# Spreading the feed-forward units over the mixing steps by a share that is filled step by step, in a two-layer hybrid decoder step

## The edit

In `mixer`, for passes 2 and 3, the jobs do0 and do1 (the mLSTM's output gates) move from before the mLSTM's chunks to among them: do0 at the start of the loop's step c = 0, do1 at c = 1. For pass 3, `mprep` (a load of decode states) moves behind them, to c = 2. In `blend`, the dense work that was given ahead of what is due is remembered up to 1.0 only, what is due grows before a mixing step's fill and not after it, and the share of dense work for each unit of mixing weight is found by bisection, so that at most `spare` (3) of the feed-forward is left behind the mixer.

```diff
     else:
         o += take(q, 'cg0') + [('gnorm', q, 0)] + take(q, 'cg1', 'dv0') + [('gfin', q, 0)] + take(q, 'dv1')
-        o += [('gfin', q, 1), ('vt', q, 3), ('vt', q, 4)] + take(q, 'dq0', 'dq1', 'dk0', 'dk1', 'do0', 'do1')
-    o += [('mprep', q)] if b else []
+        o += [('gfin', q, 1), ('vt', q, 3), ('vt', q, 4)] + take(q, 'dq0', 'dq1', 'dk0', 'dk1') + (take(q, 'do0', 'do1') if q == 0 else [])
+    o += [('mprep', q)] if ahead else []
     o += [('mc', q, 0, 0), ('mc', q, 0, 1)]
     for c in range(NC):
+        o += take(q, f'do{c}') if c < 2 and q > 1 else []
+        o += [('mprep', q)] if c == 2 and q == 3 else []
         o += ([('mc', q, c + 1, 0)] if c + 1 < NC else []) + [('mden', q, c)] + ([('mc', q, c + 1, 1)] if c + 1 < NC else [])
...
-def blend(mix, ff, spare):
-
-    total = sum(WEIGHT.get(x[0], 1.0) for x in mix if x[0] not in DENSE)
-    time = sum(dense_time(x) for x in mix + ff) - spare
+def spread(mix, ff, share):
+
     out, due, given, ff = [], 0.0, 0.0, list(ff)
     for x in mix:
         if x[0] in DENSE:
@@ -152,12 +152,25 @@
                 out.append(ff.pop(0))
             given += dense_time(x)
         else:
+            due += share * WEIGHT.get(x[0], 1.0)
+            given = min(given, due + 1.0)
             while ff and (given < due or ff[0][0] not in DENSE):
                 given += dense_time(ff[0])
                 out.append(ff.pop(0))
-            due += time * WEIGHT.get(x[0], 1.0) / total
         out.append(x)
-    return out + ff
+    return out + ff, sum(dense_time(x) for x in ff)
+
+
+def blend(mix, ff, spare):
+
+    low, high = 0.0, 4.0
+    for _ in range(40):
+        share = (low + high) / 2
+        if spread(mix, ff, share)[1] > spare:
+            low = share
+        else:
+            high = share
+    return spread(mix, ff, low)[0]
```

## The program it belongs to

```python
def _layer(h, p_l, lst, w, lb, pos, wbuf, prompt):
    u = _rmsnorm(h, w['norm1_g']) @ w['w_in']
    (a_x, a_g, b_q, b_k, b_v, c_q, c_f, c_i, c_g,
     d_q, d_k, d_v, d_o, d_i, d_f) = jnp.split(u, SPLIT_IDX, axis=-1)
    ...  # y_a RG-LRU, y_b windowed attention, y_c HGRN2, y_d mLSTM, each of 256 columns
    y = _rmsnorm(hh, norm_g).reshape(bsz, t, GROUP_W) * jax.nn.sigmoid(do)   # the end of the mLSTM
    ...
    h = h + jnp.concatenate([y_a, y_b, y_c, y_d], axis=-1) @ w['w_out']
    f = _rmsnorm(h, w['norm2_g']) @ w['w_up']
    h = h + jnp.square(jax.nn.relu(f)) @ w['w_down']
    h = h + jax.nn.sigmoid(h @ w['w_ple_gate']) * (p_l @ w['w_ple_proj'])
```

## Baseline

| what | value |
|---|---|
| time, median of 3 runs | 2954.93 us (2953.14 to 2968.19) |
| the profiled execution's own time | 2952.48 us |
| its span | 2950.7 us |
| granted TensorE clock, mean | 0.975 |
| PE busy | 2810.9 us (95%) |
| PEld (weight loads) busy | 2482.4 us (84%) |
| DVE busy | 1567.8 us (53%) |
| ACT busy | 1120.0 us (38%) |
| POOL busy | 518.2 us (18%) |
| share of PE in the chain that ended last | 77% |

### Its profile

One profiled execution on the slowest core, in us unless ns is written; L12 is line 12 of the kernel. 1 busy time (PEld: TensorE's weight loads), 2 busy tenths in 40 slices (PEclk: granted clock), 3 DMA queues, 4 the chain that ended last, 5 costly groups with the idle time before them and its releaser, 6 DMA issues.

```text
span 2950.7 us, 44352 instructions
## 1 busy us (share of the span) xinstructions
PE 2810.9 (95%) x18264; PEld 2482.4 (84%) x18264; DVE 1567.8 (53%) x2702; ACT 1120.0 (38%) x1732; POOL 518.2 (18%) x506
## 2 busy tenths in 40 slices
PE   7989998899989999999999999999999999999999
PEld 6879876677777898889988988768889879999999
DVE  6647455556546655545544555555654553443444
ACT  6442345343343443343332435333333243322232
POOL 0004031013301430112200332000330033111011
PEclk9999999999999999999998999999999899999999
DMA  4322222232232422222221342222222134222332
GB/s 164 113 74 89 84 85 87 79 115 86 72 103 82 150 93 79 87 72 86 80 86 58 94 136 86 93 67 93 93 80 81 65 98 154 90 91 93 94 97 91
DMA packets 85721, 274.26 MB, mean 93 GB/s; under 512 B 9994, under 2 KB 10762, under 8 KB 85520
## 3 DMA queue, kind: packets, MB, share of 16 engines
q1 hardware_dynamic: 71312, 243.23, 26.4%
q10 hardware_dynamic: 14208, 28.18, 2.6%
HBM read 251.31 MB, written 20.06 MB: 92 GB/s over the span
## 4 chain that ended last, share of the span: by engine, by line
PE 77%; DVE 7%; ACT 4%; issue 2%; POOL 1%; ACTq 1%; DMA 0%; POOLq 0%; DVEq 0%; SPq 0%
PE pj L678 23%; PE pj L680 23%; PE pj L679 23%; PE pm L947 2%; DVE w_lo L1701 1%; PE pm L762 1%; DVE sl L1705 1%; ACTq L1248 1%; PE pm L1044 1%; ACT w_hi L1104 1%; DVE res L1705 0%; ACT sl L1302 0%; DVE wide L2137 0%; PE pm L856 0%; DVE relu L2320 0%
## 5 line engine op out<-in xcount | busy, mean ns | idle before, releaser
L678 PE MATMUL pj<-m_hi,w_hi 128*128 128x260 f32 (+1 forms) x2320 | 747.9, 322 | 13.5 <-DVE w_lo L1701 8.9
L679 PE MATMUL pj<-m_lo,w_hi 128*128 128x260 f32 (+1 forms) x2320 | 732.3, 316 | 0.0
L680 PE MATMUL pj<-m_hi,w_lo 128*128 128x260 f32 (+1 forms) x2320 | 732.3, 316 | 0.0
L678 PE MATMUL pj<-hid,w_hi 128*128 128x260 f32 (+1 forms) x1920 | 630.2, 328 | 20.5 <-DVE res L1705 7.3
L680 PE MATMUL pj<-hid,w_lo 128*128 128x260 f32 (+1 forms) x1920 | 620.1, 323 | 0.0
L1104 ACT ACTIVATE w_hi<-w_raw 128x1024 fp32r<-128x1024 f32 x428 | 447.8, 1051 | 381.7 <-PE pj L680 358.7
L1701 DVE TENSOR_TENSOR w_lo<-w_raw,w_hi 128x1024 fp32r<-128x1024 f32 x390 | 494.9, 1271 | 52.2 <-ACT w_hi L1104 52.1
L679 PE MATMUL pj<-hid,w_hi 128*128 128x260 f32 (+1 forms) x1536 | 494.6, 322 | 0.0
L678 PEld LDWEIGHTS pj<-m_hi,w_hi 128*128 128x128 f32 x2320 | 441.5, 190 | 51.2 <-DVE w_lo L1701 11.8
L679 PEld LDWEIGHTS pj<-m_lo,w_hi 128*128 128x128 f32 x2320 | 441.0, 190 | 32.0 <-issue 3.6
L680 PEld LDWEIGHTS pj<-m_hi,w_lo 128*128 128x128 f32 x2320 | 441.1, 190 | 29.0
(11 more groups left out here) (324 smaller groups left out, 3263.4 us busy)
## 6 DMA issues: line engine op xcount, KB each, us to landing
w_raw<-in_w SPq DMA_DIRECT2D x428, 512.0 KB, 3.5
out_e<-stage SPq DMA_DIRECT2D x23, 260.0 KB, 3.1
sl<-out_e SPq DMA_DIRECT2D x23, 260.0 KB, 4.0
out_y<-res ACTq DMA_DIRECT2D x16, 260.0 KB, 4.5
out_y<-res ACTq DMA_DIRECT2D x16, 256.0 KB, 4.5
x_b<-in_x SPq DMA_DIRECT2D x4, 520.0 KB, 13.7
res<-in_x ACTq DMA_DIRECT2D x8, 260.0 KB, 4.6
res<-out_y ACTq DMA_DIRECT2D x8, 260.0 KB, 4.7
```

Source lines behind the costliest of these rows:

```text
L678: pe.matmul(out, wh, hi[:, k, c0:c1], start=(k == 0), stop=False)
L679: pe.matmul(out, wh, lo[:, k, c0:c1], start=False, stop=False)
L680: last = pe.matmul(out, wl, hi[:, k, c0:c1], start=False, stop=(k == n - 1))
```

## Forecast, written ahead of the run

The prediction took PE to bound the kernel, losing time only where idle or at half clock. Its terms, 17 + 4.5 + 6 - 3 = 24.5 us, gave 2930 us, with a range of 2911 to 2951 us.

## Measured

The edit hardly moved the run time (-0.36%).

The changed kernel takes 2947.11 us (median of 7 runs, 2940.21 to 2950.67) against 2954.96 us before (2953.14 to 2968.19). The ratio is 0.9964, 95% interval 0.9946 to 0.9981: some 8 to 11 us faster, a third to some two fifths of the gain that I forecast. The profiled execution took 2947.11 us, its span is 2945.3 us.

A forecast was written before the change was run, and what follows sets the result against it.

The forecast's parts named there:

- 17 us of clock: Last mixer's chunks in passes 2 and 3: granted clock 0.83 would recover, 8.5 us each, 17 us in both.
- 4.5 us of waits in the last mixer's chunks: PE's idle of 2.20 us before the scores, with its twin in the other pass about 4.5 us, should go.
- 6 us of waits ahead of them: Units behind the q, k and cq jobs would fill PE waits there; 6 us of them counted as gain.
- thinner filling: Share for each mixing weight falls by some 15%, thinning the HGRN2 section; 3 us taken off the gain.
- the chunk term: Last mixer's chunks, passes 2 and 3: 17 us of clock plus 4.5 us of idle would be won.
- The term ahead of the chunks: Ahead of the last mixer's chunks: 6 us gained from waits behind jobs, less 3 us for the thinner share.
- The two waits that it names: Behind the q, k and the cq jobs PE waits once for 6.4 us and once for 4.1 us.
- pass 1 would stay as it was: Pass 1 has no jobs among its steps, so hardly a surplus to forget; no gain or loss was counted.

## Review

### Why the prediction was wrong

The forecast was 2930 us (24.5 us faster: 17 us of clock and 4.5 us of waits in the last mixer's chunks, 6 us of waits ahead of them, 3 us off for thinner filling); measured were 2947.11 us, 8 to 11 us faster, less than half of it. (A unit below is one piece of the feed-forward, an up or a down; the surplus is the dense work that was given ahead of what is due.)

The direction and the mechanism in the chunks were right. The main cause of the measured gain is the clock of PE in the chunks of the last mixer in passes 2 and 3. Before, six jobs stood in front of them and the first seven or eight chunk steps had no dense work between them; PE did some 2.4 us of small matmuls, waited 2.2 us for VectorE and then ran for 17 us at 1.2 GHz in pass 3, and in the same way in pass 2. In the changed kernel the granted clock of the 50 us stretches that stood at 0.83 rose to 1.00 and 0.97, and the time that the chunks take beside the dense work fell by 11.9 us, from 51.9 to 40.0 us. With the two jobs moved, the old blend kept and every unit at its old step the kernel took 2945.23 us, the same gain, and the clock stood at 1.00 and 0.97 in its chunks too. By the trace's clock records the half-clock time in the chunks fell from 34.2 to 5.3 us, and half of the difference is 14.5 us; the waits in them grew by 1.7 us, which leaves 12.8 us, near the 11.9 us. The Trainium skill (TensorE: Matmul & The Clock Gate, Terms) puts the cost of throttled time at that time multiplied by one minus the granted share of the clock, here a half. By that rule two stretches of 17 us cost 17 us, and two traces agree with it in their first 366 us, where PE's work is the same: 10.2 us more at half clock, 5.0 us more time.

The step that failed first is the size of the chunk term, 21.5 us: it measured 11.9 us. The clock gave 14.5 of the 17 us. The waits, which I had going to zero for 4.5 us, did not go: PE is idle for 6.3 us in the two chunk stretches, before it was 4.6 us. The wait of 2.2 us at the start of the chunks became a wait of the transposes that end a chunk's step, 3.2 and 2.4 us. I took it that a wait goes when any unit stands between the steps; here the two longest waits, of 3.2 and 2.4 us, were at steps with no unit right before them. With the jobs moved in the same way, but the surplus forgotten from the chunks on only, the chunks gave 20.4 us, PE was idle for 1.3 us in them, and the kernel took 2928.96 us.

The second, and the largest, is that I treated the two parts of the change as a sum of local effects. With the new blend and the jobs left where they were the kernel took 2920.70 us, 34 us faster, and 20.6 us of its gain lie ahead of the chunks, where the changed kernel gained 1.9 us. What the changed kernel lost against that is not the place of the two jobs: with the jobs among the chunks and every feed-forward unit where that kernel has it, it took 2922.92 us; with the jobs back and the units where the changed kernel has them, 2942.99 us. Two jobs taken out of the row of six change how much surplus is forgotten, thereby the share found by bisection (0.845 in place of 0.833 in pass 2, 0.682 in place of 0.665 in pass 3), and so the number of units at 53 of the 166 mixing steps ahead of the chunks, hundreds of microseconds before the jobs. In pass 3's attention this shows as 8.6 us of idle PE against 3.1 us. So the blend gained, and the same change's move of the jobs undid most of it through the share.

The term ahead of the chunks, 6 - 3 = 3 us, measured 1.9 us, and its parts were not as I had them. The two waits that it names fell from 6.4 and 4.1 us to 4.6 us and nothing, 5.9 us together. The thinner filling cost nothing in the HGRN2's chunks: the share fell by 9% and 11%, not by some 15%, and they took 44.2 us beside the dense work, before 44.1 us, with PE never idle and the granted clock at 1.00. The preparation of the HGRN2 in pass 3 gained 6.6 us (its wait of 4.1 us and some 10 us at half clock went), and what took it back were the units' new places elsewhere, 4.3 us of it in pass 3's attention. That the sum came near is luck.

The last is that pass 1 would stay as it was, as it holds no jobs whose surplus could be forgotten. The new blend lets what is due grow before a step's fill and not after it, and 61 of the 122 steps of pass 1 have another number of units before them. Between the same matmuls pass 1 took 183.6 us beside the dense work, before 180.0 us. Over eight kernels the mean was 183.0 us with the new blend there and 179.5 us with the old one, and with pass 1 put back alone the kernel took 2943.23 us; some 3.5 us of loss are likely, but the runs do not part them from no loss.

What is not settled: how much of the changed kernel's own 8 to 11 us comes from the jobs and how much from the units, as the kernel with its units and the jobs back gained as much; which of the units, moved by one step, does what in the attention of pass 3; and which part of the new blend (the forgotten surplus, what is due growing earlier, the share) gives the 34 us that it is worth alone. Neither of the last two was tried apart.

### What to carry to other kernels

Where filler work is laid among dependent steps by a rule with a running balance, any change to the list can change the place of every unit, ahead of the change too where the rule's share is fitted to the whole list; time the rule and the list apart, and crossed, before one is judged by both. Here the sum of the two was worth 8 us, one of them 34 us, and the other 9.4 us by itself and nothing on top of the first where the units stayed in place. A stretch in which PE did only small dependent matmuls cost clock as well as waits here; the granted clock of each stretch shows it, and two dense jobs in the middle were enough to keep it. In these runs a wait was filled by a unit at the step that waits: read from the waits which one that is.

### What the runs showed of the hardware

The clock fell at other places in two kernels whose PE does the same matmuls in the same order. All eight kernels have the same order in the first 366 us or so; from the start to the same matmul it took 366.1 us in the kernel before and 371.1 us in the one with the moved jobs alone, and the trace's clock records have 13.7 us and 23.9 us at half clock there. The difference of 10.2 us at half clock is 5.1 us of time, and the pair differs by 5.0 us. The same stretch by windows, the kernel before and then the moved jobs alone:

```profile
0.00:366.00 366.00, 335.35 (x2212) 289.72 (x2213) 218.32 (x406) 157.40 (x252) 37.70 (x70) 0.98 0.32 105
```

```profile
0.00:371.00 371.00, 339.87 (x2213) 293.96 (x2213) 218.37 (x406) 157.42 (x252) 37.69 (x70) 0.97 0.32 104
```

The other engines' busy times agree to 0.1 us and PE's differs by 4.5 us, for the same work. So a pair of profiles of this kernel can differ by some 5 us with no difference in the work, and 3.6 us of this kind stood against the changed kernel in the pair that I compared.

The clock also fell to half with PE hardly idle: in the chunks of pass 3 before the change PE waited once, for 2.2 us, and then ran at 1.2 GHz for 17 us in which the trace shows no wait of it. PE's waits from 2299 to 2348 us of the kernel before, and the stretch at half clock:

```profile
PE pm L1044 <- DVE wide L1705: 2.2, 1, 2.2
```

```profile
2303.30:2320.40 17.10, 17.10 (x80) 14.28 (x81) 7.89 (x28) 4.77 (x13) 0.00 (x0) 0.50 0.01 1
```
